# Expert steps with the two down units next to one another, behind both halves of the odd up unit

## The diff under test

In each expert step TensorE now multiplies both halves of the odd up unit first and then the even and the odd down unit behind one another. Before, the even down unit stood between the two halves. The other engines' programs are unchanged.

```diff
@@ -1855,12 +1855,11 @@
                     pe.wait_ge(j_acc, j * 2 + C)
                     gather(j + 1)
                 up(j, 2 * s + 1, 0)
+                up(j, 2 * s + 1, 1)
                 if lagged:
                     if s == 1 and not first:
                         pe.wait_ge(j_ylo, j + C)
                     down_unit(j, 2 * s - 2)
-                up(j, 2 * s + 1, 1)
-                if lagged:
                     down_unit(j, 2 * s - 1)
```

## The computation

```python
def moe_swiglu(h, w_router, we_gate, we_up, we_down):     # D_MODEL 1024, D_FF_EXPERT 3584
    t = h.reshape(-1, D_MODEL)
    logits = (t @ w_router).astype(jnp.float32)
    top_v, top_i = lax.top_k(logits, TOP_K)               # 2 of 8 experts
    gates = jax.nn.softmax(top_v, axis=-1)
    comb = jnp.sum(jax.nn.one_hot(top_i, N_EXPERTS) * gates[..., None], axis=1)
    out = jnp.zeros_like(t)
    for e in range(N_EXPERTS):
        out = out + comb[:, e:e + 1] * swiglu(t, we_gate[e], we_up[e], we_down[e])
    return out.reshape(shp)
```

## The kernel as it stood

| | |
|---|---|
| time, median of 3 | 1997.4 us (1997.21 to 1997.69) |
| the profiled execution's own time | 1995.9 us |
| its span in the trace | 1994.1 us |
| TensorE (PE) matmul busy | 1923.5 us, 96% |
| VectorE (DVE) busy | 1437.8 us, 72% |
| ScalarE (ACT) busy | 1127.6 us, 57% |
| share of the chain that ended last on PE | 91% |
| loads of gate blocks of the experts | 252 of 512 KB, 5.7 us from issue to landing |

### One profiled run, no edit

One profiled execution on the slowest core, in us unless ns is written; L12 is line 12 of the kernel. 1 busy time (PEld: TensorE's weight loads), 2 busy tenths in 40 slices (PEclk: granted clock), 3 DMA queues, 4 the chain that ended last, 5 costly groups with the idle time before them and its releaser, 6 DMA issues.

```text
span 1994.1 us, 26704 instructions
## 1 busy us (share of the span) xinstructions
PE 1923.5 (96%) x9678; PEld 1571.9 (79%) x9678; DVE 1437.8 (72%) x1298; ACT 1127.6 (57%) x941; POOL 45.8 (2%) x46
## 2 busy tenths in 40 slices
PE   4999999999999999989999999999999999999996
PEld 2678777787888897778888888888888888888885
DVE  4454744445455546678898998989889898998995
ACT  3231433444433445467676776767677677676773
POOL 0000120000000003000000000000000000000000
PEclk8999999999999999999999999999999999999998
DMA  9643598767753353559999999999999999999992
GB/s 325 227 172 106 190 316 296 250 232 256 271 190 127 129 205 80 179 201 393 333 383 344 365 362 333 384 344 362 362 341 376 339 369 361 338 378 342 372 355 83
DMA packets 290984, 566.98 MB, mean 284 GB/s; under 512 B 33378, under 2 KB 79136, under 8 KB 290912
## 3 DMA queue, kind: packets, MB, share of 16 engines
q1 hardware_dynamic: 289696, 561.95, 79.0%
q0 software_dynamic: 1216, 4.02, 0.5%
HBM read 560.87 MB, written 5.04 MB: 284 GB/s over the span
## 4 chain that ended last, share of the span: by engine, by line
PE 91%; DVE 3%; issue 1%; ACT 1%; SPq 1%; DMA 1%; DVEq 1%; POOL 0%; ACTq 0%
PE pg L1471 19%; PE pg L1473 18%; PE pg L1472 18%; PE py L1471 9%; PE py L1473 9%; PE py L1472 9%; PE turn_mix L1459 2%; PE py L1780 2%; PE turn_mix L1800 1%; PE turn_mix L1466 1%; DVE lo_gu L871 1%; SPq L407 1%; DMA raw_gu<-in_w_mod_dram 1%; PE turn_mix L1525 1%; DVE scr L906 1%
## 5 line engine op out<-in xcount | busy, mean ns | idle before, releaser
L871 DVE TENSOR_TENSOR lo_gu<-raw_gu,hi_gu 128x2048 fp32r<-128x2048 f32 x330 | 743.4, 2288 | 226.9 <-ACT hi_gu L537 224.7
L537 ACT ACTIVATE hi_gu<-raw_gu 128x2048 fp32r<-128x2048 f32 x330 | 615.9, 1909 | 158.3 <-DMA raw_gu<-in_w_ff_up_dram 73.3
L1471 PE MATMUL pg<-hi_gu,a_hi 128*128 128x512 f32 x1368 | 543.6, 397 | 7.2 <-DVE a_lo L921 2.9
L1473 PE MATMUL pg<-lo_gu,a_hi 128*128 128x512 f32 x1368 | 534.2, 390 | 0.0
L1472 PE MATMUL pg<-hi_gu,a_lo 128*128 128x512 f32 x1368 | 533.0, 390 | 0.0
L879 DVE TENSOR_TENSOR lo_d<-raw_d,hi_d 128x2048 fp32r<-128x2048 f32 x148 | 339.2, 2292 | 55.3 <-ACT hi_d L552 55.3
L552 ACT ACTIVATE hi_d<-raw_d 128x2048 fp32r<-128x2048 f32 x148 | 282.6, 1910 | 151.3 <-PE py L1473 151.3
L1471 PEld LDWEIGHTS pg<-hi_gu,a_hi 128*128 128x128 f32 x1368 | 257.0, 188 | 70.5 <-issue 17.5
L1473 PEld LDWEIGHTS pg<-lo_gu,a_hi 128*128 128x128 f32 x1368 | 256.7, 188 | 55.3
L1472 PEld LDWEIGHTS pg<-hi_gu,a_lo 128*128 128x128 f32 x1368 | 257.3, 188 | 50.5
L1471 PE MATMUL py<-hi_d,hT 128*128 128x512 f32 x680 | 267.4, 393 | 5.0 <-DVE lo_d L879 5.0
(11 more groups left out here) (274 smaller groups left out, 1674.1 us busy)
## 6 DMA issues: line engine op xcount, KB each, us to landing
raw_gu<-in_we_gate_dram SPq DMA_DIRECT2D x252, 512.0 KB, 5.7
raw_gu<-in_we_up_dram SPq DMA_DIRECT2D x252, 512.0 KB, 6.4
raw_d<-in_we_down_dram SPq DMA_DIRECT2D x126, 1024.0 KB, 7.4
raw_gu<-in_w_mod_dram SPq DMA_DIRECT2D x96, 512.0 KB, 5.8
raw_gu<-in_w_ff_gate_dram SPq DMA_DIRECT2D x44, 512.0 KB, 7.7
raw_gu<-in_w_ff_up_dram SPq DMA_DIRECT2D x44, 512.0 KB, 8.6
raw_d<-in_w_ff_down_dram SPq DMA_DIRECT2D x22, 1024.0 KB, 10.4
raw_gu<-in_w_qkv_dram SPq DMA_DIRECT2D x40, 512.0 KB, 4.9
```

Of the source, the lines that this page charges most:

```text
L537: act.activation(dst[:, 4 * h:4 * h + 4, :], raw_gu[:, u.raw_slot, 4 * h:4 * h + 4, :], ACT.Copy).then_inc(gu_hi, 1)
L871: dve.tensor_tensor(lo_[:, k, :], raw_gu[:, u.raw_slot, k, :], hi_[:, k, :].bitcast(F32), ALU.subtract).then_inc(gu_lo, 1)
L1471: pe.matmul(dst, a[0], b[0], start=first, stop=False)
L1473: return pe.matmul(dst, a[0], b[1], start=False, stop=last)
```

## Forecast, written ahead of the run

The prediction took TensorE to set the time in the expert stage. Its sum was 1997.4 + 8 (changes of job) + 0.6 (other steps), so 2006.0 us, range 2001.0 to 2013.0.

## On the chip

About level: a run takes 0.33% more time than it did.

| | before | changed |
|---|---|---|
| median, 7 runs each, same chip | 1997.69 us (1997.08 to 1999.53) | 2003.73 us (2002.46 to 2006.66) |
| profiled execution's own time | 1995.9 us | 2006.09 us |
| its span | 1994.1 us | 2004.3 us |

The ratio is 1.0033, with a 95% interval of 1.0021 to 1.0045: slower by 4.2 to 9.0 us.

What follows compares the result with a forecast made beforehand.

Steps and rivals of the forecast that it cites:

- TensorE bounds the expert stage, so nothing can be gained: Expert stage, 1100 to 1800 us: TensorE's matmuls show no idle time, no matmul is removed; chance of faster 0.03.
- The even down unit ends 2.72 us later, and the cast behind it starts that much later: Expert steps: the even down unit ends 2.72 us later; ScalarE's cast of that block and work queued behind it wait.
- TensorE then waits about 1.0 us: At a change of job: token casts start near 1475.03, the remainder's first half ends near 1476.35, TensorE waits about 1.0 us.
- The term: Waits of TensorE at the changes of job: about 1.0 us at each of eight, 8 us in the sum.
- Eight changes of job: Expert stage: 252 gate loads, four a step, seven steps a job, give nine jobs and eight changes.
- 0.6 us more for steps within a job: Other steps, product of gate and up: nothing, or a few hundredths each in some fifty steps, up to 2 us; 0.6 summed.
- Raw buffers that come free 1 to 3 us later are borne by the loads: Raw buffers come free 1 to 3 us later; the loads were expected to bear it, with no term in the sum.
- the two terms above: The sum's 8 us for the changes of job and 0.6 us for the other steps.
- a lower median: The time of the kernel before from which the forecast's sum started: 1997.4 us.

## Review

### Why the prediction was right, and where its sizes were off

The main cause of the slower time: at each change of job ScalarE casts the next job's gathered tokens only after it has cast an even down block, that cast waits for the even down unit, and the change multiplies this unit 2.72 us later. The tokens' low part then reaches TensorE late. Each of the eight changes of job takes about 0.91 us longer (16.79 to 17.70 us in the step across it), 7.3 us in all; the expert stage takes 7.37 us longer, the medians differ by 6.0 us (4.2 to 9.0 by the interval of the ratio). That this order on ScalarE is the cause was shown by an edit there: with TensorE's new order kept and the token casts put ahead of the down cast, the kernel took 1997.74 us against 1997.38 us for the one before.

The prediction, point by point:

- *TensorE bounds the expert stage, so nothing can be gained.* This held. TensorE had no idle time from 1100 to 1800 us, and no step inside a job made the stage longer by more than 0.03 us.
- *The even down unit ends 2.72 us later, and the cast behind it starts that much later.* This held. Measured from the start of that cast to the moment when the new job's first weight load was due, the distance was 5.01 us before (1470.39 to 1475.40) and 2.30 us after (1479.83 to 1482.13). The difference is 2.71 us.
- *TensorE then waits about 1.0 us.* The load was 0.99 us late (1483.12 against 1482.13), so the chain of casts was sized rightly: 1.82 us from the start of the down cast to that of the token cast, 0.65 to the low part, 0.82 to TensorE. Two small errors nearly cancelled in it: the token cast was forecast 1.92 us behind the start of the down cast, and for the way from the end of the low part's first half (about 1482.95) to TensorE, 0.17 us, nothing was counted. The step, though, grew by 0.91 us. After the wait the first matmul starts together with its weight load (both 1483.12), where in steady work it comes some 0.22 us behind it, and the second load of this kind follows after 0.56 us where 0.68 is the rule. So about a tenth of a microsecond of a wait came back by the step's end. The term was 8 us and measured 7.3.
- *Eight changes of job.* Held: TensorE waited eight times for the tokens' low part (`a_lo`).
- *0.6 us more for steps within a job.* This term was there because the product of gate and up would end only 0.17 us ahead of the transposes that need it, and it measured nothing. In the first two lines below, of the kernel after, the product ended at 1519.19 and the transposes loaded at 1519.37, 0.18 us later. The margin was missed once, in the last job (last two lines below): the load of the transposes came 0.22 us late behind the product. Their matmul at 1944.95 still stood 0.23 us behind the one before it (1944.72), as in steady work, so this cost nothing: the step by the loads was 17.26 us against 17.08, and the next 16.64 against 16.81.
- *Raw buffers that come free 1 to 3 us later are borne by the loads.* Held: with the late down units kept and only ScalarE's order mended, or with six of seven steps in the new order, jobs took 123.35 us, as before.

The margin in the timeline of the kernel after, in an ordinary step and where it was missed:

```profile
1518.51 0.68 DVE L1356 TENSOR_TENSOR hidden<-pg,hidden 128x512 f32<-128x512 f32 x1
...
1519.37 0.58 PEld L1800 LDWEIGHTS turn_mix<-ident,hidden 128*128 128x128 f32 x4
...
1944.91 0.42 PEld L1800 LDWEIGHTS turn_mix<-ident,hidden 128*128 128x128 f32 x4 [0.22 <-DVE hidden L1356]
1944.95 0.62 PE L1800 MATMUL turn_mix<-ident,hidden 128*128 128x128 f32 x4
```

The forecast of 2006.0 us lies 2.3 us above the measured 2003.73; 1.3 us of that are the two terms above (8.6 summed, 7.3 to 7.4 in the trace). The rest, about a microsecond, is that the medians differ by 6.0 us where the traces show 7.4 in the stage, less the 0.3 us by which the sum started from a lower median; 7.4 lies within the interval of 4.2 to 9.0.

The same gap eight times over on the engine that should be saturated is what the Trainium skill, "Perfetto Trace Analysis", section "Optimization Strategy", calls consistent bubbles, which it says can mean too little memory for the next tile. Here that reading would have led astray: no buffer was added, and moving two casts took all eight gaps away (4.9 us of waits to none). The same section's other advice, to find the semaphore that ends the gap and what updates it, led to the cause: the tokens' low part (`a_lo`) on VectorE, behind their cast (`a_hi`), behind the cast `hi_d` on ScalarE, behind the even down unit.

### What to carry to other kernels

When two blocks of a saturated engine are exchanged, sum up for each result that comes later the whole in-order queue of the engine that consumes it, up to the first thing the saturated engine needs; the block's own consumer may have slack while an unrelated instruction queued behind it has none. Look separately at places that come once in many steps (here one of seven): a chain that has 0.18 us to spare in the ordinary step was 1 us short there, while a summed wait that more than doubled (151 to 295 us on ScalarE) was worth nothing. An instruction whose inputs are ready should stand ahead of one that waits, if something near its deadline hangs on it: this made the exchange free, though it gained nothing over the kernel before.

### What the runs showed of the hardware

The clock after the routing steps differed between five executions whose instructions are the same up to there. From 857 to 873 us the mean granted clock was 0.90, 0.69, 0.66, 0.68 and 0.73 of 2.4 GHz in the five profiled executions, and the first transposition of the experts stood at 880.0 us in the first and 882.3 to 884.3 us in the others. So the profiles of kernels that differ only later lay up to 4 us apart at this point, more than half of the effect studied here, and distances inside the stage (equal to 0.03 us in nearly every step) are the better measure. With the token casts moved ahead of the down cast, the profiled execution took 2000.1 us where the median of that kernel was 1997.74, for all that its jobs were exactly as long as before.
